# A hybrid decoder trunk on one core: 32 unused bytes behind each tile of x and of the channel mixers' activations

### What does this kernel compute?

```python
for i in range(DEPTH):                       # DEPTH = 2
    m = moba_mixer(h, ...) if i % 2 == 0 else retention_mixer(h, ...)
    h = layer_norm(DEEPNORM_ALPHA * h + m, ln_g[i, 0], ln_b[i, 0])
    f = conv_ffn(h, ffn_w_in[i], ffn_conv_w[i], ffn_conv_b[i], ffn_w_out[i])
    h = layer_norm(DEEPNORM_ALPHA * h + f, ln_g[i, 1], ln_b[i, 1])

def conv_ffn(x, w_in, conv_w, conv_b, w_out):   # FFN_DIM = 5632
    u = jnp.einsum('bsd,df->bsf', x, w_in)      # 2048 -> 2 * 5632
    up = jnp.pad(u, ((0, 0), (CONV_WIDTH - 1, 0), (0, 0)))
    c = conv_b + up[:, 0:S] * conv_w[0]
    for j in range(1, CONV_WIDTH):
        c = c + up[:, j:j + S] * conv_w[j]
    g, val = jnp.split(c, 2, axis=-1)
    return jnp.einsum('bsf,fd->bsd', jax.nn.gelu(g) * val, w_out)
```

### What does the change do?

Each tile of `x_parts` and of `hid_hi` and `hid_lo` gets eight float32 numbers behind it that nothing reads or writes (`STEP`). A tile of x then starts 2080 bytes after the one before instead of 2048, and a tile of hidden 1056 instead of 1024; all that is allocated after them moves up with them. The wide matmul takes both parts of a tile of x by a plain slice, which is the same 512 numbers.

```diff
 CK = 2
+STEP = 8
 RING = 4
...
-        x_parts = sb("x_parts", [P, KT, 2, SEQ], F32R)
-        x_hi, x_lo = x_parts[:, :, 0], x_parts[:, :, 1]
+        x_parts = sb("x_parts", [P, KT, 2 * SEQ + STEP], F32R)[:, :, 0:2 * SEQ]
+        x_hi, x_lo = x_parts[:, :, 0:SEQ], x_parts[:, :, SEQ:2 * SEQ]
...
-        arena = sb("arena", [P, 2 * FT * SEQ])
-        arena_at = nc.sbuf_base - word * 2 * FT * SEQ
+        arena = sb("arena", [P, 2 * FT * (SEQ + STEP)])
+        arena_at = nc.sbuf_base - word * 2 * FT * (SEQ + STEP)
...
-            size = word * (2 * FT * SEQ if start == arena_at else 2 * D)
+            size = word * (2 * FT * (SEQ + STEP) if start == arena_at else 2 * D)
...
-        hid_hi, hid_lo = views(arena_at, ("hid_hi", [P, FT, SEQ], F32R), ("hid_lo", [P, FT, SEQ], F32R))
+        hid_hi, hid_lo = [one[:, :, 0:SEQ] for one in views(
+            arena_at, ("hid_hi", [P, FT, SEQ + STEP], F32R), ("hid_lo", [P, FT, SEQ + STEP], F32R))]
...
-                                  x_parts[:, CK * s + k].rearrange("p a n -> p (a n)"),
+                                  x_parts[:, CK * s + k],
```

### Where does the old version spend its time?

One profiled execution on the slowest core, in us unless ns is written; L12 is line 12 of the kernel. 1 busy time (PEld: TensorE's weight loads), 2 busy tenths in 40 slices (PEclk: granted clock), 3 DMA queues, 4 the chain that ended last, 5 costly groups with the idle time before them and its releaser, 6 DMA issues.

```text
span 2646.7 us, 40802 instructions
## 1 busy us (share of the span) xinstructions
PE 2612.0 (99%) x14368; PEld 2266.8 (86%) x14368; DVE 1600.4 (60%) x1842; ACT 1257.2 (48%) x1387; POOL 15.2 (1%) x38
## 2 busy tenths in 40 slices
PE   8999999999999999999999999999999999999998
PEld 8999888888888888888888888888788888888886
DVE  5666657666666654475555555554666666665455
ACT  4444435565656443334444444343365656554332
POOL 0000000000000000000000000000000000000000
PEclk9999999999999999999999999999999999999999
DMA  6545564555555565655555555566455555556654
GB/s 221 175 163 171 174 223 158 191 189 188 188 188 189 204 216 192 192 177 175 169 182 177 175 177 174 178 222 197 155 188 190 186 194 183 194 190 228 196 188 148
DMA packets 136978, 493.78 MB, mean 187 GB/s; under 512 B 15056, under 2 KB 17104, under 8 KB 135888
## 3 DMA queue, kind: packets, MB, share of 16 engines
q1 hardware_dynamic: 133136, 481.49, 55.1%
q10 hardware_dynamic: 3776, 11.37, 1.2%
HBM read 490.70 MB, written 2.10 MB: 186 GB/s over the span
## 4 chain that ended last, share of the span: by engine, by line
PE 98%; DVE 1%; DMA 0%; POOL 0%; issue 0%; ACT 0%; DVEq 0%; POOLq 0%; ACTq 0%
PE acc_ab L330 12%; PE acc_cm L330 12%; PE acc_ab L272 11%; PE acc_ab L274 11%; PE acc_ab L275 11%; PE acc_ab L333 6%; PE acc_cm L333 6%; PE acc_ab L289 5%; PE acc_ab L291 5%; PE acc_ab L293 5%; PE acc_cm L272 3%; PE acc_cm L275 3%; PE acc_cm L274 3%; PE acc_cm L356 1%; PE acc_cm L460 0%; DVE h L847 0%
## 5 line engine op out<-in xcount | busy, mean ns | idle before, releaser
L727 DVE TENSOR_TENSOR w_lo<-raw,w_hi 128x1024 fp32r<-128x1024 f32 x912 | 1105.8, 1223 | 838.2 <-ACT w_hi L507 835.2
L507 ACT ACTIVATE w_hi<-raw 128x1024 fp32r<-128x1024 f32 x912 | 948.7, 1055 | 882.7 <-PE acc_ab L275 469.7
L330 PE MATMUL acc_ab<-x_parts,w_hi 128*128 128x512 f32 x1408 | 493.7, 396 | 0.0
L330 PE MATMUL acc_cm<-x_parts,w_hi 128*128 128x512 f32 x1408 | 489.1, 394 | 0.0
L333 PE MATMUL acc_ab<-x_parts,w_lo 128*128 128x256 f32 x1408 | 391.4, 278 | 0.0
L333 PE MATMUL acc_cm<-x_parts,w_lo 128*128 128x256 f32 x1408 | 390.0, 277 | 0.0
L330 PEld LDWEIGHTS acc_ab<-x_parts,w_hi 128*128 128x128 f32 x1408 | 265.5, 189 | 61.3
L330 PEld LDWEIGHTS acc_cm<-x_parts,w_hi 128*128 128x128 f32 x1408 | 264.0, 188 | 61.3
L289 PE MATMUL acc_ab<-x_parts,w_hi 128*128 128x256 f32 x1024 | 295.8, 289 | 2.1 <-DVE w_lo L727 2.1
L291 PE MATMUL acc_ab<-x_parts,w_hi 128*128 128x256 f32 x1024 | 291.6, 285 | 0.0
L293 PE MATMUL acc_ab<-x_parts,w_lo 128*128 128x256 f32 x1024 | 291.6, 285 | 0.0
(11 more groups left out here) (111 smaller groups left out, 2839.2 us busy)
## 6 DMA issues: line engine op xcount, KB each, us to landing
raw<-in_weights_dram SPq DMA_DIRECT2D x912, 512.0 KB, 4.0
ln_gain<-in_ln_g_dram ACTq DMA_DIRECT2D x4, 1024.0 KB, 7.8
ln_bias<-in_ln_b_dram ACTq DMA_DIRECT2D x4, 1024.0 KB, 11.3
h<-in_x_dram SPq DMA_DIRECT2D x4, 512.0 KB, 8.4
decay_sb<-in_decay_tab_dram ACTq DMA_DIRECT2D x1, 1024.0 KB, 6.9
out_dram<-h SPq DMA_DIRECT2D x4, 256.0 KB, 2.5
out_dram<-h ACTq DMA_DIRECT2D x3, 256.0 KB, 2.5
conv_par<-in_conv_in_dram ACTq DMA_DIRECT2D x1, 352.0 KB, 11.4
```

The lines of the kernel that those rows point to most:

```text
L330: pe.matmul(acc[:, f], w_hi[:, s % RING, k, c], x_parts[:, CK * s + k].rearrange("p a n -> p (a n)"), start=s == 0 and k == 0, stop=False, ...
L507: return act.activation(o, i, ACT.Copy)
L727: dve.tensor_tensor(w_lo[:, s], raw[:, s], w_hi[:, s].bitcast(F32), ALU.subtract).then_inc(lo_ready, 1)
```

### What were the times without the change?

| what | before |
|---|---|
| runs (us) | 2647.94, 2647.67, 2648.49 |
| profiled execution (us) | 2648.49, span 2646.7 |
| granted TensorE clock | 0.995 of full speed |
| busy: VectorE, ScalarE | 1600.4 us (60%), 1257.2 us (48%) |
| weight loads of TensorE | 2266.8 us (86%), beside its matmuls |
| chain that ended last | TensorE 98%, VectorE 1% |
| read from HBM | 490.70 MB, 186 GB/s |

### Faster or slower?

New time over old: 1.0082, so slower.

The changed kernel takes 2670.86 us (median of 4 runs, 2670.05 to 2672.29) against 2647.81 us of the kernel before beside it (4 runs, 2647.19 to 2648.49): a ratio of 1.0082, 95% interval [1.0065, 1.0100], 23 us slower.

The account below looks back on a forecast made before the run. The prediction took TensorE to bound the kernel, busy 2612.0 of 2646.7 us. With no instruction or byte removed and the 13 ns a matmul held fixed, the sum was 0 us: 2646 us, between 2612 and 2660 us.

Parts of the forecast that it names:

- TensorE bounds the kernel: Whole kernel: TensorE busy 2612.0 of 2646.7 us, largest wait group 13.7 us; other engines' address effects stay behind it.
- About 13 ns of each matmul: Channel mixer and down projection: 12.5 to 13 ns a matmul left over, taken as fixed cost; sum 0 us, chance 0.49.
- no row had a start off the large powers of two: Caveat on the profile rows: a constant address clash can't be excluded; all 14368 matmuls times 13 ns are 187 us.
- the walk more likely takes a part of the 13 ns away: All matmuls: a tenth to a fifth of 187 us goes, ending about 2610 to 2630 us; faster by over 0.2%, chance 0.34.
- The way to the slower side: Reads at odd multiples of 32 bytes: 6 ns on some 3500 matmuls, 21 us, ending at 2669 us; chance 0.17.
- The range, 2612 to 2660 us: Whole kernel: span predicted around 2646 us; within 0.2% had chance 0.49.

### Why was the prediction wrong?

The prediction said 2646 us and no change; the kernel took 2670.86 us against 2647.81 us. The main cause: TensorE's spacing depends on where the weights that it loads start against the operand that it streams, modulo 256 bytes. In the kernel before, all of them share one start modulo 256 bytes, by the sizes of what is allocated; the 32 bytes behind each tile put seven of eight tiles off it. In the down projection alone a matmul went from 228.6 to 234.2 ns on average, 11.7 us in all. That it is where the operands start and no other part of the change was shown directly: with the ring of weights moved by 128 bytes against everything else, and no tile walking, the kernel took 2686.02 us, 38 us above the shortest time of before, and output projections that the change never touched went from 269.7 to 276.0 us. That it is one start against another follows from two more runs: with every address moved by 32 bytes, and so no start against another, no stage moved by more than 0.3 us; with 256 bytes behind each tile of x the stages outside the up projection stood as before.

- *TensorE bounds the kernel, and only the spacing of its matmuls can move the end.* Right. Its waits stayed where they were (the longest group 13.7 us before, 13.2 after), VectorE kept its 1600 us, and the changes of spacing by stage, -5.9 + 6.3 + 9.5 + 11.7 us, add up to the 21.6 us between the spans.
- *About 13 ns of each matmul beyond its streaming columns look like a fixed cost, since they are alike in all stages and hardly spread, so the sum is 0 us.* This is the step that failed. They were alike because every read in that trace had the same relative start; a cost that was never varied looks fixed. With the tiles at eight different offsets, the six matmuls of one tile of hidden took 1386 to 1414 ns instead of 1360, and with the ring 128 bytes off all tiles took 1394 to 1395 ns: the rest of 13 ns became 18 to 22 ns in the one case and 19 ns in the other. The prediction did say that no row had a start off the large powers of two, and then gave this little weight.
- *If addresses matter, the walk more likely takes a part of the 13 ns away.* Wrong in sign for three of four stages. Only where x streams in pieces of 256 columns did it gain, 376.6 to 370.7 us, 1.9 ns a matmul. The up projections lost 6.3 us, the value and gate products 9.5 us and the down projections 11.7 us. (For the up projections that holds against the shorter of two rhythms, told below.)
- *The way to the slower side: odd multiples of 32 bytes cost 6 ns on some 3500 matmuls, ending at 2669 us.* The time is nearly the measured one, the mechanism is not. A start at 32 bytes costs nothing by itself: with all addresses moved by 32 bytes together the profiled run took 2647.81 us and every stage was as before within 0.3 us. And odd tiles of hidden are not the slow ones: the six matmuls took 1386.0 ns in tile 1, 1391.3 in tile 2 and 1414.4 in tile 4. The 3500 matmuls came from no row; the loss lies on some 9700 at 1.1 to 5.5 ns, less a gain on 3072.
- *The range, 2612 to 2660 us.* Missed by 11 us, since the route to 2669 us was priced and then left outside.

How large the loss is depends on what before does. In the up projection a kernel whose tiles of x stand as before against the weights keeps one of two rhythms through a layer: a chunk of 16 matmuls every 2773 ns or every 2827 ns, some 9 us apart over a layer. In 41 runs beside the experiments the kernel before took 2647.6 to 2648.9 us seven times, 2655.9 to 2658.5 us twenty times and 2664.8 to 2667.5 us fourteen times. The four runs of the comparison were all of the first kind, so the 23 us are the loss against the best case; beside before's mixed runs the changed kernel was slower by 0.47% [0.27%, 0.67%]. With 32 bytes behind each tile of x there is one cluster (ten runs within 2.4 us where hidden was left as before), at an up projection of 986 us, between the 980 us of two layers in the short rhythm and the 1000 us of two in the long one.

The Trainium skill, in "SBUF — State Buffer", section "Who interferes with whom", gives TensorE two independent read ports, one for the streaming operand and one for the weight loads, and names the port pair that VectorE and GpSimd share as the only place where engines contend. By that the offset should have cost nothing; the matmuls of the mixers' output projections, 226.9 ns apart on average before and 232.4 ns with the ring moved (waits left out), differ from it, and the measurement decides. The same skill, in "TensorE: Matmul & The Clock Gate", section "Back-to-back issue gap", says that in a stream of weight loads and matmuls both set the spacing; the trace fits that, with 226.7 ns where 512 columns at 2.4 GHz are 213.3 ns.

A clash of TensorE with VectorE or ScalarE is not the cause. With the ring moved, the matmuls of the down projection were 232.4 ns apart on average where both engines stood idle from one start to the next, 232.3 ns where both were busy throughout, and 232.4 ns where one of them was.

Left open: what each offset costs by itself. In the value and gate products even the tiles that stood as before against the weights lost 15 ns over six matmuls, most of it at the step to the next tile, and the loss of a tile did not grow in order with its offset. A rule on each read's own start that spares 32 bytes and charges 128 is not excluded either, as no run moved every address by 128 bytes. Open as well: which of the two reads gives way to the other and how, since no trace shows a single read; and what decides, at the start of a layer, which of the two rhythms the up projection falls into.

### What carries over to other kernels?

In a kernel bound by TensorE with a weight load for each matmul, keep the loaded and the streamed tensors at the same start modulo 256 bytes, and treat any unused bytes between or inside tensors as a change to TensorE's spacing. In this kernel, with fp32r operands, 256 bytes behind each tile of x left the value and gate products at 441.9 us where 32 bytes cost them 9.5 us; x streaming in 256 columns was the one exception that gained from unequal starts. A cost that is equal in all rows is not thereby fixed: ask first what the rows had in common. When runs of one kernel fall into clusters, take the distances from start to start by stage before comparing two medians, for a change can be measured against the best cluster or against the mixture.

### What did the runs show of the hardware that was not expected?

- Relative starts matter to TensorE here, with a period of 256 bytes. Aligned, a 512-column matmul with its own weight load comes every 226.7 ns and a 256-column one every 120.0 ns; with the ring of weights 128 bytes off, six matmuls of a tile of hidden take 1394 ns for 1360. With tiles at different offsets some take up to 1414 ns, and tiles that are aligned themselves can lose too (1387.6 ns for 1372.9 in the value and gate products). For x streaming 256 columns the offset is a small gain, 118 for 120 ns at the median.
- At equal starts the up projection has two steady rhythms, 2773 and 2827 ns a chunk, each kept through a layer, and three total times, 9 us apart, for one and the same kernel. With x's starts walking by 32 bytes a chunk takes 2792 ns in both layers and the runs stand in one cluster, between those times for the up projection; with the ring 128 bytes off it takes 2809 ns in both, four runs within 0.12 us.
